# One PSUM bank for attention results instead of two, five for turned probabilities instead of four, and results moved first in ScalarE's step

**Profiler page.** How to read it: one execution, slowest core, us unless ns; L and a number is a source line. 1 busy time by engine, 2 the same in 40 slices (tenths; PEclk the granted TensorE clock), 3 DMA queues, 4 the chain that set the end, 5 groups by cost and what they waited for, 6 DMA issues and landing times. The chain is left out here.

```text
span 2447.6 us, 36536 instructions
## 1 busy us (share of the span) xinstructions
PE 2381.9 (97%) x13441; PEld 2050.0 (84%) x13441; DVE 1358.7 (56%) x2768; ACT 1120.2 (46%) x2036; POOL 613.7 (25%) x719
## 2 busy tenths in 40 slices
PE   8999999999997999999999999989999999999998
PEld 7888889999886888888888888877888888887787
DVE  3332122121004888888888888845544576667633
ACT  2131111011113888888888888831013555657300
POOL 0000000000000355555455555525430000000343
PEclk9999999999998999999999999999999999999999
DMA  6425344332215554456644456357533443447672
GB/s 198 137 77 140 112 121 121 112 115 104 69 63 129 115 124 116 110 119 140 139 116 111 115 125 138 105 174 235 164 130 98 146 153 120 139 138 242 224 256 83
DMA packets 221258, 328.78 MB, mean 134 GB/s; under 512 B 17420, under 2 KB 144716, under 8 KB 215260
## 3 DMA queue, kind: packets, MB, share of 16 engines
q1 hardware_dynamic: 220568, 325.91, 47.1%
q0 software_dynamic: 512, 0.53, 0.1%
HBM read 199.89 MB, written 126.48 MB: 133 GB/s over the span
## 5 line engine op out<-in xcount | busy, mean ns | idle before, releaser
L886 DVE TENSOR_TENSOR at_pl<-at_tps,at_ph 128x512 fp32r<-128x512 f32 (+3 forms) x640 | 370.8, 604 | 16.0 <-ACT at_ph L817 16.0
L817 ACT ACTIVATE at_ph<-at_tps 128x512 fp32r<-128x512 f32 (+3 forms) x640 | 318.5, 537 | 130.1 <-PE at_tps L734 122.6
L323 ACT ACTIVATE pa_stg<-pa_ps 128x512 fp32r<-128x512 f32 (+1 forms) x128 | 76.5, 598 | 637.5 <-PE pa_ps L250 637.5
L734 PE MATMUL at_tps<-at_ident,at_probs 128*128 128x128 f32 x2176 | 341.0, 274 | 7.2 <-DVE at_pl L886 7.2
L754 PE MATMUL at_ops<-at_ph,at_val 128*128 128x256 f32 (+1 forms) x1152 | 315.7, 296 | 0.3 <-DVE at_pl L886 0.2
L807 ACT ACTIVATE at_probs<-at_probs,at_least 128x128 f32<-128x128 f32 (+15 forms) x256 | 308.1, 1204 | 9.1 <-DVE at_least L875 8.9
L250 PE MATMUL pa_ps<-pa_xh,pa_wh 128*128 128x512 f32 x768 | 301.0, 392 | 3.4 <-DVE pa_wl L376 3.4
L722 PE MATMUL at_sps<-at_k,at_q 128*128 128x512 f32 (+3 forms) x640 | 279.2, 436 | 24.6 <-DMA at_k<-forget_sums 15.0
L250 PE MATMUL pa_ps<-pa_xl,pa_wh 128*128 128x512 f32 x768 | 300.0, 391 | 0.0
L250 PE MATMUL pa_ps<-pa_xh,pa_wl 128*128 128x512 f32 x768 | 299.9, 390 | 0.0
L754 PE MATMUL at_ops<-at_pl,at_val 128*128 128x256 f32 (+1 forms) x1152 | 295.2, 282 | 0.0
(11 more groups left out here) (186 smaller groups left out, 4548.9 us busy)
## 6 DMA issues: line engine op xcount, KB each, us to landing
at_q<-q_halves SPq DMA_DIRECT2D x45, 512.0 KB
at_k<-k_halves SPq DMA_DIRECT2D x45, 512.0 KB
q_halves<-pa_stg SPq DMA_DIRECT2D x32, 512.0 KB, 3.9
k_halves<-pa_stg SPq DMA_DIRECT2D x32, 512.0 KB, 3.7
v_halves<-pa_stg SPq DMA_DIRECT2D x32, 512.0 KB, 2.8
y_gated<-re_work SPq DMA_DIRECT2D x32, 512.0 KB, 3.0
at_val<-v_halves SPq DMA_DIRECT2D x15, 1024.0 KB, 17.3
pa_wst<-in_attn_w_in SPq DMA_DIRECT2D x14, 1024.0 KB, 7.2
```

Source lines behind the costliest of these rows:

```text
L323: nc.scalar.activation(out, source(kind, s), func, scale=scale).then_inc(evac_h, 1)
L734: mm = nc.tensor.transpose(tps[c % TB][:, k, :], probs[s % ROWS][:, t0:t0 + P], ident[:, :])
L817: nc.scalar.activation(ph[g % 2][:, j * PB:j * PB + n, i % 2 * P:(i % 2 + 1) * P], tps[c % TB][:, 0:n, :], ACT.Copy).then_inc(high_out, 1)
L886: nc.vector.tensor_tensor(pl[g % 2][at], tps[c % TB][:, 0:n, :], raw(ph[g % 2][at]), ALU.subtract)\
```

**Timings so far.**

- median of 3 runs: 2448.28 us (2444.05 to 2450.11)
- the profiled execution: 2449.44 us, span 2447.6 us
- granted TensorE clock, mean of the span: 0.991 of full speed
- TensorE busy: 2381.9 us (97%)
- VectorE busy: 1358.7 us (56%)
- ScalarE busy: 1120.2 us (46%)
- GpSimd busy: 613.7 us (25%)
- TensorE: transposes L734: 341.0 us, 2176 times, mean 274 ns
- TensorE: result matmuls L754: 315.7 + 295.2 us, 2304 times
- ScalarE: high copies L817: 318.5 us, 640 times, mean 537 ns
- ScalarE: exponentials L807: 308.1 us, 256 records, mean 1204 ns
- VectorE: low parts L886: 370.8 us, 640 times, mean 604 ns

**Reference program.**

```python
proj = jnp.einsum("bsd,de->bse", x, w_in)
q, k, v, gate = jnp.split(proj[..., :4 * ATTN_WIDTH], 4, axis=-1)
f_logit = proj[..., 4 * ATTN_WIDTH:] + b_f
cum = jnp.cumsum(jax.nn.log_sigmoid(f_logit), axis=1).transpose(0, 2, 1)
# 16 heads of 64; q scaled by 64 ** -0.5; blocks of 128 query rows
for blk in range(S // Q_BLOCK):
    q0 = blk * Q_BLOCK
    q1 = q0 + Q_BLOCK
    s = jnp.einsum("bhqd,bhkd->bhqk", q[:, :, q0:q1], k[:, :, :q1])
    s = s + cum[:, :, q0:q1, None] - cum[:, :, None, :q1]
    causal = (q0 + jnp.arange(Q_BLOCK))[:, None] >= jnp.arange(q1)[None, :]
    p = jax.nn.softmax(jnp.where(causal, s, -jnp.inf), axis=-1)
    outs.append(jnp.einsum("bhqk,bhkd->bhqd", p, v[:, :, :q1]))
o = jnp.concatenate(outs, axis=2).transpose(0, 2, 1, 3).reshape(B, S, ATTN_WIDTH)
return jnp.einsum("bse,ed->bsd", o * jax.nn.silu(gate), w_out)
```

**Modification.** The results have one PSUM bank, `ops`, where two took turns. The bank that is free goes to the turned probabilities (`TB` from 4 to 5), whose banks and the score banks are now counted through over all rounds, since 5 doesn't divide the number of chunks in a round. The first result matmul of a group waits for the move of the group just before it, and every fourth group also for the move of the inverse denominators. In ScalarE's step the move stands ahead of the high copies and the exponential, where it stood behind them.

```diff
--- before.py
+++ after.py
@@ -479,12 +479,12 @@
     ROWS = 4
     TURN_LAG = 3
     SKIP = 3
-    SB, TB = 2, 4
+    SB, TB = 2, 5
     HG = GT // 2
     LAG = 4
     AR = LAG + 2
     ALL = GROUPS * PAIRS
-    assert CH % SB == 0 and CH % TB == 0 and GROUPS % 4 == 0
+    assert GROUPS % 4 == 0
 
     def chunks_before(it, s):
 
@@ -539,7 +539,7 @@
         mask = a.sb("mask", [P, BANK])
         sps = [a.ps(f"sps{i}", [P, BANK]) for i in range(SB)]
         tps = [a.ps(f"tps{i}", [P, PB, P]) for i in range(TB)]
-        ops = [a.ps(f"ops{i}", [P, 2, GW]) for i in range(2)]
+        ops = a.ps("ops", [P, 2, GW])
         inverse_sums = nc.dram_tensor("inverse_sums", (2, HG * GW), F32, kind="Internal").ap()
 
         def result(n):
@@ -715,7 +715,7 @@
                     wait(pe, head_loaded[hp], 128 * (it + hp))
                 c = first[s] + j
                 w = width(s, j)
-                out = sps[c % SB][:, 0:w]
+                out = sps[(it * CH + c) % SB][:, 0:w]
                 wait(pe, scores_out, it * CH + c - SB + 1)
                 keys = slice(j * BANK, j * BANK + w)
                 K = HEAD_DIM + 4
@@ -731,7 +731,7 @@
                 wait(pe, low_out, it * CH + c - TB + 1)
                 for k in range(width(s, j) // P):
                     t0 = (j * PB + k) * P
-                    mm = nc.tensor.transpose(tps[c % TB][:, k, :], probs[s % ROWS][:, t0:t0 + P], ident[:, :])
+                    mm = nc.tensor.transpose(tps[(it * CH + c) % TB][:, k, :], probs[s % ROWS][:, t0:t0 + P], ident[:, :])
                 mm.then_inc(turned, 1)
 
             def weigh(it, g, lo, hi):
@@ -745,20 +745,20 @@
                     elif gh == 0:
                         wait(pe, val_loaded[hp], 16 * (it + hp))
                     wait(pe, low_out, it * CH + first[2 * g + 1] + n_chunks[2 * g + 1])
-                    wait(pe, moved, 2 * (it * GROUPS + g - 1))
-                    if g % HG == 0:
-                        wait(pe, rden_out, (it * GROUPS + g) // HG)
+                    wait(pe, moved, 2 * (it * GROUPS + g))
+                    if g % HG == HG - 1:
+                        wait(pe, rden_out, (it * GROUPS + g) // HG + 1)
                 for kt in range(lo, hi):
                     c0 = P if kt == KT - 1 else 0
                     for t in (ph, pl):
-                        mm = nc.tensor.matmul(ops[b][:, 0, c0:GW], val[hp][:, kt, :], t[b][:, kt, c0:GW],
+                        mm = nc.tensor.matmul(ops[:, 0, c0:GW], val[hp][:, kt, :], t[b][:, kt, c0:GW],
                                               start=(kt == 0 and t is ph), stop=(kt == KT - 1 and t is pl))
                 if hi == KT:
                     mm.then_inc(weighed, 1)
                     if g % HG == HG - 2:
                         f = (it * GROUPS + g) // HG
                         wait(pe, rden_ready, f + 1)
-                        nc.tensor.transpose(ops[b][0:2 * HG, 1, 0:P], rden[:, f % 2, :], ident[:, :]).then_inc(rden_turned, 1)
+                        nc.tensor.transpose(ops[0:2 * HG, 1, 0:P], rden[:, f % 2, :], ident[:, :]).then_inc(rden_turned, 1)
 
             def step(it, s, begun):
 
@@ -815,7 +815,7 @@
                 c, n = first[s] + j, width(s, j) // P
                 wait(act, turned, it * CH + c + 1)
                 nc.scalar.activation(ph[g % 2][:, j * PB:j * PB + n, i % 2 * P:(i % 2 + 1) * P],
-                                     tps[c % TB][:, 0:n, :], ACT.Copy).then_inc(high_out, 1)
+                                     tps[(it * CH + c) % TB][:, 0:n, :], ACT.Copy).then_inc(high_out, 1)
 
             def move(it, g):
                 n, b = it * GROUPS + g, g % 2
@@ -824,11 +824,11 @@
                     f = n // HG
                     act.wait_ge(rden_turned, f + 1)
                     wait(act, rden_stored, 16 * (f - 1))
-                    nc.scalar.activation(rden_rows[:, f % 2, :], ops[b][0:2 * HG, 1, 0:P], ACT.Copy).then_inc(rden_out, 1)
+                    nc.scalar.activation(rden_rows[:, f % 2, :], ops[0:2 * HG, 1, 0:P], ACT.Copy).then_inc(rden_out, 1)
                 wait(act, summed, n - 1)
                 wait(act, gated, 2 * (n - AR + 1))
-                nc.scalar.activation(att[:, n % AR, :], ops[b][0:HEAD_DIM, 0, :], ACT.Copy).then_inc(moved, 1)
-                nc.scalar.activation(low_sum[:, b, :], ops[b][HEAD_DIM:P, 0, :], ACT.Copy).then_inc(moved, 1)
+                nc.scalar.activation(att[:, n % AR, :], ops[0:HEAD_DIM, 0, :], ACT.Copy).then_inc(moved, 1)
+                nc.scalar.activation(low_sum[:, b, :], ops[HEAD_DIM:P, 0, :], ACT.Copy).then_inc(moved, 1)
 
             def step(it, s, begun):
 
@@ -838,10 +838,10 @@
                         run(it, n)
                     elif n < 0 and begun:
                         run(it - 1, n + STEPS)
+                if (s - TURN_LAG) % 2 == 0:
+                    at(TURN_LAG + 3, lambda t, n: move(t, n // 2))
                 at(TURN_LAG, lambda t, n: [high(t, n, j) for j in range(n_chunks[n])])
                 at(1, exps)
-                if (s - TURN_LAG) % 2 == 0:
-                    at(TURN_LAG + 3, lambda t, n: move(t, n // 2))
 
             for s in range(STEPS):
                 step(0, s, False)
@@ -869,7 +869,7 @@
                 wait(dve, scored, it * CH + c + 1)
                 if j:
                     wait(dve, scores_out, it * CH + c)
-                out, scores, found = probs[s % ROWS][:, j * BANK:j * BANK + w], sps[c % SB][:, 0:w], least[:, s % ROWS, j:j + 1]
+                out, scores, found = probs[s % ROWS][:, j * BANK:j * BANK + w], sps[(it * CH + c) % SB][:, 0:w], least[:, s % ROWS, j:j + 1]
                 before = least[:, s % ROWS, j - 1:j] if j else None
                 if j + 1 == n_chunks[s]:
                     nc.vector.tensor_tensor_reduce(out, scores, mask[:, BANK - w:], 1.0, before if j else 3 * MASKED,
@@ -883,7 +883,7 @@
                 c, n = first[s] + j, width(s, j) // P
                 wait(dve, high_out, it * CH + c + 1)
                 at = (slice(None), slice(j * PB, j * PB + n), slice(i % 2 * P, (i % 2 + 1) * P))
-                nc.vector.tensor_tensor(pl[g % 2][at], tps[c % TB][:, 0:n, :], raw(ph[g % 2][at]), ALU.subtract)\
+                nc.vector.tensor_tensor(pl[g % 2][at], tps[(it * CH + c) % TB][:, 0:n, :], raw(ph[g % 2][at]), ALU.subtract)\
                     .then_inc(low_out, 1)
 
             def invert(it, g):
```

**Effect.** The edit cost 0.75% of the run time.

| | kernel before | kernel after |
|---|---|---|
| median | 2446.16 us (2443.9 to 2450.11, 4 runs) | 2464.81 us (2462.2 to 2467.71, 4 runs) |
| ratio to the kernel before | | 1.0075, 95% interval 1.0055 to 1.0094 |
| profiled execution, span | 2449.44 us, 2447.6 us | 2467.71 us, 2465.9 us |
| TensorE busy in the span | 2381.9 us | 2381.7 us |
| first to last copy of a result (L830, start) | 784.5 to 1614.3 us | 782.1 to 1633.7 us |

The change makes the kernel 18.65 us slower, 0.75%. The work is the same (TensorE is busy for 2381.7 us where it was for 2381.9), and the clock is the same. The last copy of a result starts 19.4 us later, so the time is lost inside the attention stage.

A forecast was written before the change was run, and what follows sets the result against it. It took TensorE to bound the attention stage, busy 818.7 of 836.0 us. Waits of 1.9 us per head, 30 us over 16 heads, less 8 to 10 for the buffer, made about 20 us slower: 2468 us, range 2444 to 2492.

The forecast's parts named there:

- TensorE sets the time in this stage: Attention stage: TensorE is busy 818.7 of 836.0 us, at most 17.3 us of idle can be won, new waits count fully.
- At the long rows the bank comes 1.2 us late: Result bank at the long rows: free at about 1028.9, wanted by TensorE at 1027.67, a wait of 1.2 us.
- At the next group three copies cost 0.6 to 0.7 us: Group with the turned denominators: copies of 0.25, 0.39 and 0.38 us against about 0.6 us of other TensorE work.
- The other six groups of a head are free in time: Result bank, all but two of a head's eight groups: ScalarE's move is done in time, so no wait.
- The fifth buffer gives 8 to 10 us: Turned probabilities: removes TensorE's 7.2 us of waits for the freeing subtraction, perhaps 8 to 10 us with what lies behind.
- The place of the copies in ScalarE's step: ScalarE's step: the move comes first but still behind the previous step's exponential; no cost was given for the place itself.
- The sum: Attention stage: 1.9 us per head, 30 us over 16 heads, less 8 to 10 us, about 20 us slower.
- The strongest way to the other side: ScalarE in attention runs far enough ahead to free the bank in time: about 2438 us; chance of faster 0.13.

**Why the prediction came out right, and where it was off.**

The change took a second result bank away, gave it to the turned probabilities, and put the two copies that empty the result bank first in ScalarE's step. It made the kernel 18.65 us slower (2464.81 us against 2446.16, ratio 1.0075, 1.0055 to 1.0094). The main cause is that TensorE now waits for ScalarE to empty the single result bank, twice in each of 16 heads. With two banks and four buffers, and the copies first, the kernel took 2451.8 us; with one bank and the rest the same, 2471.2 us. That is 19.3 us for the bank, and TensorE's wait for ScalarE's copies in that trace is 24.7 us. In the changed kernel itself it is 25.6 us in 34 places.

Point by point:

- **TensorE sets the time in this stage, so a wait counts in full.** Right. Its busy time in the whole span stayed at 2381.7 us against 2381.9, and the balance of its two waits, 25.6 us come and 6.8 us gone, is 18.8 us, beside the 18.65 us measured.
- **At the long rows the bank comes 1.2 us late, since the copies stand behind the exponential over 2048 keys.** Right: the weight load ahead of the result matmul stood idle for 1.20 us. A run that moved only these copies, one group in eight, ahead of that exponential took 2449.8 us, 15.0 us less. So most of the loss is one place in a head of 53 us.
- **At the next group three copies cost 0.6 to 0.7 us.** Right in size: 0.95 us ahead of the weight load, of which 0.33 us were there before. The working didn't give it: copies of 1.02 us less 0.6 us of other work of TensorE are 0.4 us. In the changed kernel the copies end at 1039.99 us and the last subtraction that this group needs at 1039.33, so it is the copies that hold TensorE. No run removed this wait alone. With all copies, or those of one group in eight, moved ahead of the exponential, a wait of 0.56 and 0.55 us per head stayed here, but in these two kernels the copies and the subtraction end within 0.05 us of each other (1035.36 and 1035.41 us in the second), so it can't be put down to the copies there.
- **The other six groups of a head are free in time.** Right: 34 waits in 16 heads leave two over, and these are of 0.34 and 0.23 us.
- **The fifth buffer gives 8 to 10 us.** Somewhat too much: 7.2 us of wait fell to 0.4, and without the fifth buffer the changed kernel takes 2471.2 us, so the buffer is worth 6.3 us.
- **The place of the copies in ScalarE's step was given no price.** This step was missing. With two banks and four buffers the new place alone cost 5.1 us (2451.8 against 2446.7 us, ratio 1.0021, 1.0011 to 1.0031): the copies push back the high copies, the subtractions behind them and so the turned buffers, and TensorE's wait for these went from 7.2 to 11.5 us. In the changed kernel it doesn't show. With one bank and still four buffers it is down to 5.9 us already, as TensorE then stands at the result bank just ahead of the place; the fifth buffer took the rest, down to 0.4 us.
- **The sum: 30 us for the bank less 8 to 10 for the buffer.** It came near, in part by luck. By the idle times of the weight loads, 1.82 and 0.60 us per head or 29 and 10 us over 16 heads, both terms fit. By the matmuls' waits they are 25.6 and 6.8 us. By the runs, one change after the other, the place cost 5.1 us and the bank 19.3 us, and the fifth buffer gave back 6.3 us: 18.1 us. Read this way both terms were too large and a third was missing, and these misses cancelled in the forecast of 20 us.
- **The strongest way to the other side was that ScalarE, free of the late copies, would run ahead.** It can't. Its last high copy waits for TensorE's last turn of the step, and the exponential stands behind it: in the changed kernel the last turn ends at 1029.71 us, its high copy follows at 1029.74, and the exponential starts at 1030.02 and is 1.99 us long, whatever was gained before. ScalarE's queue was served in the order of the program here, with the copies at 1032.01 right behind the exponential's last piece. The Trainium skill, page "PSUM — Partial Sum Buffer", section "Engine vs sequencer instructions", calls ScalarE's queue strictly first in, first out. The trace agrees.

What stays open: whether the second half of the result bank, which is mostly unused, could hold the next group's results. It was not tried. The Trainium skill, page "PSUM — Partial Sum Buffer", section "PSUM bank collisions raise a hardware error", says that two engines may not be in one bank and quarter of the partitions at once, whichever columns they touch; by that a half can't stand in for a bank while ScalarE reads the other. No run here shows it.

A second thing is only partly explained. With all copies ahead of the exponentials the kernel took 2460.1 us, not the 2449 us that closing the gap had promised. Of this, 5.6 us are lost in the last head. Its trace shows two idle times of TensorE there, 2.58 and 2.82 us, each behind a piece of the next stage's weights that came late, and behind each of them 3 us in which the clock was granted at 0.50. The rest against the run that moved one group, 52.61 less 52.30 or 0.31 us per head, was not taken apart. The trace has one wait that the other run lacks: a weight load of the turns stands 0.34 us for a late exponential, in 15 places. No run shows what it costs.

**What to carry to other kernels.**

Before a second buffer is given up, put two times of each round side by side: when the bottleneck engine next wants the buffer, and when the engine that empties it can get there, which is the end of whatever stands ahead of it in its queue, at its longest. Here six rounds of eight had time to spare but for two short waits, and two did not. All of it cost 25.6 us, while the buffer's new place gave back 6.3. Where only one round is late, only its copy has to stand ahead of the long instruction: that gave back 15.0 us, and doing the same to all rounds gave back 4.8.

**What the runs showed of the hardware that was not expected.**

In the kernel with all copies ahead of the exponentials TensorE stood idle twice in the last head, for 2.58 us until 1595.94 and for 2.82 us until 1609.20. The granted clock, 1.00 until then, was 0.50 from 1597 to 1600 us and again from 1611 to 1614 us, and 1.00 between the two. Result matmuls that follow each other by 0.12 us elsewhere started 0.21 us apart from 1597.29 us on, that is at the lower of the two levels, 1.2 instead of 2.4 GHz.

The same is seen where the attention stage ends and TensorE waits for data of the next: in the kernel before it stood idle for 5.35 us until 1652.57, and the clock was 0.50 from 1653 to 1655 us. But in the changed kernel an idle time of 2.83 us until 1669.26 left the clock at 1.00 up to 1680 us, and one of 1.89 us, in the kernel with one bank and four buffers, left it at 1.00 too (from 1675 to 1685 us). The gaps of 1.20 and 0.95 us in each head of the changed kernel left it at 1.00 in every stretch of 52 or 104 us from 831 to 1611 us. So idle times of nearly the same length were followed by a fall in one place (2.82 us) and by none in another (2.83 us), and what decides between them is not shown.
